# Transposing the normalised rows of the middle tiles by DMA instead of on TensorE

### What is the reference?

```python
z = x @ w_in + b_in                                  # 1024 -> 1536
u, a, g = split(z)                                   # 512 each
v = a * sigmoid(g)
mix = concat(pool_mixer(u), conv_mixer(v))           # windows 2..16; depthwise conv of 31 taps, LayerNorm, silu
h = layer_norm(ALPHA * x + mix @ w_out + b_out, ln1_g, ln1_b)
f = square(relu(h @ w_up))                           # 1024 -> 4096
y = layer_norm(ALPHA * h + f @ w_down, ln2_g, ln2_b) # 4096 -> 1024
```

### Which lines change?

In the tiles 1 to 14 the transposes on TensorE are dropped. ScalarE, after it has written a chunk of 128 normalised rows, issues a DMA that writes the chunk transposed into hT. VectorE waits for the four transfers of a tile and then multiplies and adds the scale and bias in place, one operation for each of the eight blocks of features. ScalarE's share of the copies to hT goes. The third block of the next tile's input projection is no longer split. VectorE does four taps before this step instead of two copies, three taps and two copies.

```diff
+        by_dma = lambda t: not smp(t) and 0 < t < last
@@ pe_up
-                        pe.wait_ge(s_hTa if k // 2 % 2 == 0 else s_hTd, (t, k))
+                        pe.wait_ge(s_hTa if k // 2 % 2 == 0 and not by_dma(t) else s_hTd, (t, k))
@@ pe_program
                 pe_inproj(nx, 1, (i, 1))
-                pe_turn_rows(i, (i, 2))
+                pe_inproj(nx, 2, (i, 2))
@@ act_relu2
-            if not smp(t) and mc < 8 and t < last:
+            if by_dma(t) and mc < 8:
+                act.wait_ge(s_tq[mc // 2], t)
+            elif t == 0 and mc < 8:
                 act.wait_ge(s_tp, (t, 3))
@@
+        def act_turn(t, c):
+
+            act.wait_ge(s_nb, (t, c))
+            act.wait_ge(s_up, (t - 1, 31))
+            act.e.dma_start_transpose(out=hT[:, :, c * 128:(c + 1) * 128], in_=NBF(t, c)).then_inc(s_tq[c].h, s_tq[c].tick(t))
@@ act_program
-                for c in range(3):
+                for c in range(4):
                     act_nb(i, c)
-                act_glu(nx, 2)
-                act_nb(i, 3)
-                act_glu(nx, 3)
-                act_hT(i, 0)
-                if i > 0:
+                    if by_dma(i):
+                        act_turn(i, c)
+                    if c > 1:
+                        act_glu(nx, c)
+                if i == 0:
+                    act_hT(i, 0)
+                else:
                     act_uhist(nx)
                 act_u(nx, 0)
-                act_hT(i, 2)
+                if i == 0:
+                    act_hT(i, 2)
@@
+        def dve_turned(t):
+
+            for c in range(4):
+                dve.wait_ge(s_tq[c], t)
+            for f in range(8):
+                dve.e.tensor_scalar(out=hT[:, f, :], in0=hT[:, f, :], scalar1=pcol(P_G1, f), scalar2=pcol(P_B1, f), op0=ALU.mult,
+                                    op1=ALU.add).then_inc(s_hTd.h, s_hTd.tick((t, f)))
@@ dve_program
-                dve_hT(i, 1)
                 if i == 0:
+                    dve_hT(i, 1)
                     dve_nmean1("s", 0)
-                step(taps, 3)
-                dve_hT(i, 3)
+                    step(taps, 3)
+                    dve_hT(i, 3)
+                else:
+                    step(taps, 4)
+                    dve_turned(i)
```

More of the change, by code:

```diff
@@ L212, in emit @@
         s_row, s_hu, s_hv = ev("rows_in", 16), ev("hist_us", 16), ev("hist_vs", 16)
+        s_tq = [ev(f"turned_dma{c}", 16) for c in range(4)]
         s_yl = [ev(f"y_last{c}", 16) for c in range(4)]
```

### Where does the old version spend its time?

One profiled execution on the slowest core, in us unless ns is written; L12 is line 12 of the kernel. 1 busy time (PEld: TensorE's weight loads), 2 busy tenths in 40 slices (PEclk: granted clock), 3 DMA queues, 4 the chain that ended last, 5 costly groups with the idle time before them and its releaser, 6 DMA issues.

```text
span 2495.3 us, 40559 instructions; the slowest of 8 cores (2488.6 to 2495.3 us)
## 1 busy us (share of the span) xinstructions
PE 2451.4 (98%) x12174; PEld 1138.4 (46%) x12174; DVE 1957.2 (78%) x3228; ACT 1140.4 (46%) x1746; POOL 1294.1 (52%) x984
## 2 busy tenths in 40 slices
PE   9789999999999999999999999999999999999998
PEld 4345444444444444444444444444444444444463
DVE  5877697887969788796977879788796978879713
ACT  4453471534626254462625537263552625446270
POOL 4774283562917357281644818265391735639160
PEclk9999999999999999999999999999999999999999
DMA  9679599654747465474755647464464746546453
GB/s 184 183 136 209 174 229 252 213 176 157 225 149 230 152 190 199 167 217 149 229 153 172 216 157 227 148 222 160 167 219 144 242 150 202 180 165 203 144 178 103
DMA packets 78824, 459.68 MB, mean 184 GB/s; under 512 B 10865, under 2 KB 13169, under 8 KB 31761
## 3 DMA queue, kind: packets, MB, share of 16 engines
q1 hardware_dynamic: 61378, 380.42, 45.9%
q0 software_dynamic: 17232, 76.65, 15.1%
HBM read 446.33 MB, written 55.82 MB: 201 GB/s over the span
## 4 chain that ended last, share of the span: by engine, by line
PE 93%; DMA 2%; POOL 2%; issue 1%; DVE 1%; ACT 1%; POOLq 0%; ACTq 0%; DVEq 0%; SPq 0%
PE bank L446 33%; PE bank L464 32%; PE bank L313 13%; PE bank L409 8%; PE bank L494 2%; PE bank L424 1%; DMA sb_wring<-wscr 1%; PE bank L479 1%; PE bank L340 1%; POOL sb_acc L1398 1%; DMA wscr<-sb_wring 1%; DMA sb_wring<-wblk 1%; PE bank L352 1%; PE bank L390 0%; POOL sb_xrt L1482 0%
## 5 line engine op out<-in xcount | busy, mean ns | idle before, releaser
L979 DVE SCALAR_TENSOR_TENSOR bank<-sb_vext,sb_params,bank 128x512 f32<-128x512 f32 x1740 | 1154.4, 751 | 0.0
L446 PE MATMUL bank<-sb_hT,sb_wring 128*128 128x512 bf16 x3904 | 847.7, 380 | 0.5 <-DMA sb_wring<-wblk 0.5
L464 PE MATMUL bank<-sb_wring,sb_rb 128*128 128x512 bf16 x3808 | 829.4, 380 | 5.5 <-DMA sb_wring<-wscr 5.5
L446 PEld LDWEIGHTS bank<-sb_hT,sb_wring 128*128 128x128 bf16 x3904 | 381.9, 98 | 461.2 <-issue 3.1
L464 PEld LDWEIGHTS bank<-sb_wring,sb_rb 128*128 128x128 bf16 x3808 | 372.5, 98 | 453.0 <-issue 8.4
L1459 POOL TENSOR_TENSOR sb_stat<-sb_stat,sb_mhalf 128x1 f32<-128x1 f32 (+1 forms) x65 | 37.9, 583 | 732.3 <-DVE sb_stat L1183 732.3
L790 ACT ACTIVATE sb_rtmp<-bank 128x512 f32<-128x512 f32 (+1 forms) x525 | 307.5, 586 | 204.4 <-PE bank L446 202.0
L800 ACT ACTIVATE sb_rb<-sb_rtmp 128x512 bf16<-128x512 f32 (+1 forms) x524 | 324.9, 620 | 49.3 <-ACT sb_rtmp L790 1.5
L313 PE MATMUL bank<-sb_xT,sb_wring 128*128 128x512 bf16 x1440 | 323.2, 379 | 0.0
L1170 DVE TENSOR_TENSOR sb_xrt<-bank,sb_xrt 128x512 f32<-128x512 f32 x128 | 88.2, 689 | 283.5 <-PE bank L464 268.1
L692 ACT ACTIVATE sb_tmp<-sb_acc 128x512 f32<-128x512 f32 x64 | 38.2, 622 | 563.6 <-DVE sb_acc L984 563.1
(11 more groups left out here) (161 smaller groups left out, 1958.0 us busy)
## 6 DMA issues: line engine op xcount, KB each, us to landing
sb_wring<-wscr SPq DMA_DIRECT2D x305, 1024.0 KB, 5.6
sb_xrt<-xp SPq DMA_DIRECT2D x64, 512.0 KB, 14.7
yp<-sb_xrt POOLq DMA_DIRECT2D x60, 512.0 KB, 5.7
sb_wring<-wblk POOLq DMA_DIRECT2D x21, 1024.0 KB, 16.3
wscr<-sb_wring SPq DMA_DIRECT2D x18, 1024.0 KB, 14.6
sb_xT<-xpt POOLq DMA_DIRECT2D x15, 1024.0 KB, 16.2
sb_xrt<-wblk POOLq DMA_DIRECT2D x4, 1024.0 KB, 18.8
wscr<-sb_xrt SPq DMA_DIRECT2D x3, 1024.0 KB, 9.0
```

The source lines that it names most:

```text
L446: mm = pe.e.matmul(out, w[:, k, i * 128:(i + 1) * 128], HT(t)[:, k, 0:T], start=k == 0, stop=k == 7)
L464: mm = pe.e.matmul(o[0:n, :], rb[:, m, c * 128:(c + 1) * 128], w[:, k, :], start=qd == 0 and k == 0, stop=qd == 3 and k == 7)
L979: dve.e.scalar_tensor_tensor(out=o[:], in0=src, scalar=wk, in1=o[:], op0=ALU.mult, op1=ALU.add).then_inc(s_tap.h, s_tap.tick((t, c, k)))
```

### How long did it take before?

| what | value |
|---|---|
| time, median of 3 runs | 2521.56 us (2511.97 to 2997.73) |
| the profiled execution: its time | 2496.29 us |
| its span on the slowest core | 2495.3 us |
| TensorE matmul busy | 2451.4 us, 98% |
| VectorE busy | 1957.2 us, 78% |
| ScalarE busy | 1140.4 us, 46% |
| GpSimd busy | 1294.1 us, 52% |
| DMA, q1 hardware_dynamic | 380.42 MB, 45.9% of 16 engines' span |

### What was expected?

TensorE was taken to bound the kernel; 25 us won from dropped transposes against 28 us lost waiting for hT gave no visible change: 2513 us, range 2480 to 2595.

### What happened to the run time?

The kernel now needs 7.4% more time.

The changed kernel takes 1.0741 times as long, 95% interval [1.0684, 1.0798]: 2683.52 to 2721.06 us, against 2511.97 to 2521.56 us before.

What follows compares the result with a forecast made beforehand.

Steps and rivals of the forecast that it cites:

- The step that failed: Before the up-projection: eight VectorE operations of at most 0.49 us end by 1507.9 us; TensorE loses 1 us or so.
- The transposes: PE transposes on the chain in 14 middle tiles: dropping them wins 1.79 us a tile, 25 us in all, 1.0%.
- The landing of a transfer: Transposing 256 KB transfer into hT: estimated like a 1 MB weight block, 5.6 us, landing at about 1504.0 us.
- The stall from issue, landing and the eight operations: TensorE ahead of the up-projection: 1 us or so, made about 2 us a tile by issue time on ScalarE.
- 28 us lost and 25 us won: Likeliest case: about 2 us a tile lost against the dropped transposes, no visible change; within 2% had chance 0.64.
- VectorE's longer work: VectorE's added work in a tile: paid from slack later in the tile, so given no price.
- The rival to slower: Transfers share DMA engines with output-projection reloads, land in 11.2 us: 98 us less 25, about 2585 us; slower over 2%: 0.33.

### Why was the prediction wrong?

**The main cause.** The kernel is 7.4% slower, and more than half of that comes from VectorE waiting for GpSimd. The eight new operations of VectorE read and write hT in SBUF, and one that meets a GpSimd operation lasts until that one has ended. Alone they take 0.40 us, beside GpSimd's 2.35 us operations up to 2.98 us, and 1.13 us in the mean on the slowest core. With GpSimd's last output chunks held back until the eight were through, all 112 on core 3 took 0.40 to 0.41 us, and the kernel went from 1.0741 to 1.0305 times the time before. The landing of the transfers hardly moved by it: of the 75.7 us that TensorE waited less on core 3, 7.5 us lie ahead of the last landing and 68.2 us behind it. With the same eight steps on ScalarE, and GpSimd as it was, none was stretched (0.80 to 0.83 us). The Trainium skill, SBUF — State Buffer, in "SBUF: two separate sides", says that VectorE's second port pair is shared with GpSimd and locked for a whole instruction, so that the other blocks until it ends; the trace agrees, with VectorE's operations ending 0.15 to 0.17 us after GpSimd's.

**The step that failed.** The prediction took the eight in-place operations at no more than 0.49 us each, 3.9 us in all, from the duration of the old copies from PSUM to hT, and so let TensorE lose about 1 us to landing and operations. In one tile of core 3 (at 1444 us) the eight took 10.4 us. The old duration was taken for an upper bound. But the old operation had its source in PSUM, and none of its 60 on core 0 took over 0.545 us. The new one has source and destination in SBUF. It was faster alone and slower in this place, since it comes after the landing, and just then GpSimd writes the last output chunks of the tile before. That it is the form and not VectorE as such that waits is seen on the taps, which read one operand from SBUF and accumulate in PSUM: 1740 of them run beside GpSimd all through the kernel and take 0.734 to 0.752 us, every one.

Both halves of this stand in the trace of the kernel before. In the tile that the prediction worked with, an operation of VectorE on one column of statistics, all in SBUF, takes 0.16 us alone and 2.23 us when it begins inside a GpSimd operation, and it ends with it (start us, us; VectorE, then GpSimd):

```profile
1493.98 0.16 DVE L1126 SCALAR_TENSOR_TENSOR sb_stat<-sb_stat 128x1 f32<-128x1 f32 x1
1494.83 2.23 DVE L1126 SCALAR_TENSOR_TENSOR sb_stat<-sb_stat 128x1 f32<-128x1 f32 x1 [0.68 <-POOL sb_stat L1453]
...
1494.69 2.35 POOL L1480 TENSOR_TENSOR sb_xrt<-sb_xrt,sb_row 128x1024 f32<-128x1024 f32 x1
```

On the eight cores this operation began 128 times inside a GpSimd operation and took 2.22 to 2.25 us each time. The old copies, on the other hand, did not wait: two on each core began inside a GpSimd operation, and these 16 took 0.53 to 0.55 us, as always. On core 0:

```profile
2242.80 1.00 DVE L1160 TENSOR_SCALAR sb_hT<-bank,sb_params 128x512 bf16<-128x512 bf16 x2 [0.31 <-PE bank L424]
...
2242.66 2.36 POOL L1482 TENSOR_TENSOR sb_xrt<-sb_xrt,sb_row 128x1024 f32<-128x1024 f32 x1
```

**A term that was missing: TensorE's clock.** The prediction counted the stall alone. In the stalls the granted clock fell to 0.50 (1.2 GHz; read in one tile of core 3), and the up projection then began below full clock (0.73 in its first 9 us there). On core 3 its matmuls were busy 897.8 us instead of 847.7 us, 50.1 us for the same matmuls. The sum on that core: 149.2 us of waiting for hT, plus 50.1 us, less the 25.1 us of the transposes, is 174 us; measured were 171.1 us. With GpSimd held back it is 73.5 + 31.2 - 25.1 = 79.6 us, and measured were 80.0 us. The first two terms shrink together: a shorter stall also costs less clock.

**What was right.** The transposes were said to give back 1.79 us a tile, and with that the two sums above close to within 3 us. The landing of a transfer was guessed from a weight block, 5.6 us; the median was 6.9 us on the slowest core and 5.9 to 7.2 us on all. The stall from issue, landing and the eight operations was put at about 2 us a tile. It was 3.9 us in the median tile of the eight cores with GpSimd held back, so that the eight were not stretched, and 2.6 us with scale and bias left out: small, as forecast, though about twice the size. (The forecast's own terms, 28 us lost and 25 us won, come to 2515 us if they start from the 2512 us of the fastest execution before, and not to 2513 us; the start is not named.) VectorE's longer work was given no price, as there was slack later in the tile. There was: on core 0 its wait ahead of the down projection's first sum was 283.5 us in all before and is 265.2 us after.

**What was too low.** The prediction gave every tile the same landing. In tile 1 TensorE waited 24 to 33 us for the transfers on every core, with scale and bias left out, and in single later tiles of five cores 10.7 to 43.4 us. One such wait on any core moves the end, as the slowest of eight counts. With GpSimd's load of x and its output stores put behind the landing, the waits after tile 1 fell to 9.9 us and less in the execution that was traced, but not all executions became faster, so what makes a landing late is only partly shown. It is not the transposing transfers alone that are late: in the five tiles with long waits on core 0 of the changed kernel, the weight block issued next after the last of them landed after 15.6 to 25.2 us, and after 5.5 to 10.3 us in the other nine. The Trainium skill, DMA: Bandwidth & Descriptors, in "Queues, rings and completion order", says that each DMA engine takes its queues in turn, a packet at a time; the traces do not speak against it, with a DMA share of 0.94 to 1.00 in the stall and 1056 packets of about 250 B in each transfer (59136 / 56; 14.69 MB / 59136), but no run takes the queues apart.

**The rival to slower.** The prediction's own way to slower was a landing after 11.2 us in every tile, for about 2585 us. The sign was right. With scale and bias left out, so that the transfers stood alone, the kernel took 2597 to 2613 us, though by a few long waits and not by a late landing in every tile. By this it was somewhat under half of the loss, 0.035 of 0.074.

### What carries over to other kernels?

An operation's duration is carried over only with its operands' places: moved from PSUM to SBUF, VectorE's step went from 0.54 us to 0.40 us alone, and to 1.13 us in the mean beside GpSimd, so look at what GpSimd does in the same microseconds before a VectorE step is put on the critical path. Where a trace has a short VectorE operation that now and then lasts until the GpSimd operation beside it ends, as 0.16 us that became 2.23 us here, the wait is already to be seen. Count a TensorE stall with its clock: on core 3, 149 us of waiting brought 50 us of slower matmuls. And where a transfer replaces work that had a fixed time, the landing that counts is the late one on the slowest core, not the median.

### What did the runs show of the hardware?

- A transposing transfer of 256 KB, SBUF to SBUF, lands 3.0 us after its issue at the best, 5.9 to 7.2 us in the median by core, and up to 37.8 us in the changed kernel. A plain weight block of 1 MB beside it landed in 5.7 us.
- Its issue held ScalarE's queue on core 0 for 1.25 to 5.4 us, 1.57 us in the median. One issue at 1639.70 us took 2.78 us, and ScalarE's next operation, a GLU copy, began at 1642.63 us.
- VectorE's in-place step over 512 bf16 elements takes 0.40 us, and 0.56 us when neighbours in its pattern are two elements apart; both forms wait for GpSimd, and the taps, with one operand in PSUM, do not (0.734 to 0.752 us).
- Not every operation of VectorE with all its operands in SBUF waits for GpSimd. In the kernel before, on eight cores, 224 LayerNorm statistics (BATCH_NORM_STATS2, line 1113, 128x512 f32) began inside a GpSimd operation and took 0.693 to 0.697 us, as they do alone.
